# The v stage of a two-layer decoder: row sums moved and split between engines, last outputs one by one, result stored in pieces

## The diff under test

Four things, in both layers except the last:

1. In iteration 1 the first group of picks is weighed and its row 0 added in the third tile, rows 1 and 2 in the fourth, row 3 after the iteration. The rest of the first four iterations is written out; the loop begins at its second round.
2. The last group of picks is weighed after iteration 30, ahead of iteration 31. Its four rows are no longer added by DVE: GpSimd multiplies each by its value and sums them into `rest` (in the space of `misc` that held the scatter's offsets and gates), and DVE adds `rest` to x after the second of its six adds.
3. TensorE does the last two tiles together: banks 0 to 2 of tile 126, then, when tile 127 is ready, banks 0 to 2 of tile 127, then for banks 3 to 5 tile 126 and tile 127, counting `ended` after each bank. DVE counts its adds in `settled`.
4. In layer 1, SP stores x by token tiles as they are settled: the first, the last (gathered) one, the second, and the third in two halves. `finish` is left out.

```diff
-        self.counts = {"added": HK, "weighed": HK // 4, ... "ended": 2 * TD,
+        self.counts = {"added": HK - 4, "weighed": HK // 4, ... "ended": 2 * TD,
+                       "rest": 1, "settled": 2 * TD + 1,
...
+        rest = misc[:, 0:2, :].rearrange("p n t -> p (n t)")
+        stored = k.sig("out_stored")
... SyncE, at its end
+            if out is not None:
+                for n, (t, cols) in ((1, (0, slice(0, D))), (2, (TD, slice(0, D))), (4, (1, slice(0, D))),
+                                     (5, (2, slice(0, 512))), (6, (2, slice(512, D)))):
+                    sp.wait_ge(s_["settled"].sem, s_["settled"].done(n))
+                    sp.dma_start(out[t * P:(t + 1) * P, cols], x[:, t, cols]).then_inc(stored.sem, 16)
+                sp.wait_ge(stored.sem, stored.base + 5 * 16)
... TensorE; output(par, a, o) is the three matmuls of one bank
+            def last_products(g, par):
+                pe.wait_ge(v_lo.sem, g * GT + v_lo.done(0))
+                pe.wait_ge(weighted.sem, g * GT + weighted.done(0))
+                for o in range(NO // 2):
+                    output(par, 0, o)
+                pe.wait_ge(v_lo.sem, g * GT + v_lo.done(1))
+                pe.wait_ge(weighted.sem, g * GT + weighted.done(1))
+                for o in range(NO):
+                    if o >= NO // 2:
+                        output(par, 0, o)
+                    output(par, 1, o, final=True).then_inc(s_["ended"].sem, 1)
...
-            products(NG - 1, 1, final=True)
+            last_products(NG - 1, 1)
... GpSimd, at its end
+            pool.wait_ge(s_["weighed"].sem, s_["weighed"].done(HK // 4 - 1))
+            for j in range(HK - 4, HK):
+                b = j % NV
+                pool.wait_ge(ga.v_in[b].sem, ga.v_in[b].base + 16 * (j // NV + 1))
+                if j == HK - 4:
+                    pool.tensor_scalar(rest, gv[:, b, :], gz[:, j:j + 1], None, ALU.mult)
+                else:
+                    pool.tensor_scalar(gv[:, b, :], gv[:, b, :], gz[:, j:j + 1], None, ALU.mult)
+                    pool.drain()
+                    last = pool.tensor_tensor(rest, rest, gv[:, b, :], ALU.add)
+            last.then_inc(s_["rest"].sem, 1)
... VectorE
-            def iteration(i, rows):
+            def iteration(i, rows, places=((0,), (1,), (2,), (3,))):
...
-                        if q == 0:
-                            weigh(*rows)
-                        add_row(*rows, q)
+                        for r in places[q]:
+                            if r == 0:
+                                weigh(*rows)
+                            add_row(*rows, r)
...
-            with dve.Fori(0, NI // 4 - 1) as i:
+            iteration(1, (0, 0), places=((), (), (0,), (1, 2)))
+            add_row(0, 0, 3)
+            for half in range(1, 4):
+                iteration(half + 1, (half, half))
+            with dve.Fori(1, NI // 4 - 1) as i:
                 for half in range(4):
                     iteration(i * 4 + (half + 1), (i * 4 + half, half))
             for half in range(3):
                 iteration(NI - 3 + half, (NI - 4 + half, half))
-            weigh(NI - 1, 3)
-            for q in range(4):
-                add_row(NI - 1, 3, q)
+                if half == 1:
+                    weigh(NI - 1, 3)
             for o in range(NO):
...
-                dve.tensor_tensor(part, part, psy[:, o, :], ALU.add)
+                dve.tensor_tensor(part, part, psy[:, o, :], ALU.add).then_inc(s_["settled"].sem, 1)
+                if o == 1:
+                    dve.wait_ge(s_["rest"].sem, s_["rest"].done(0))
+                    dve.tensor_tensor(x[:, TD, :], x[:, TD, :], rest, ALU.add).then_inc(s_["settled"].sem, 1)
```

More of the change, by code:

```diff
@@ L1691, in __init__ @@
         self.scattered = [k.sig(f"ga_scattered{t}") for t in range(TD)]
-        self.counts = {"added": HK, "weighed": HK // 4, "mul": NK, "ah": NK, "ended": 2 * TD,
+        self.counts = {"added": HK - 4, "weighed": HK // 4, "mul": NK, "ah": NK, "ended": 2 * TD,
+                       "rest": 1, "settled": 2 * TD + 1,
                        "early_mul": 2 * GT, "early_ah": 2 * GT, "early": 2 * GT, "early_gates": 2 * 16}
@@ L1768, in reduced_angles, with peer @@
     return dve.tensor_scalar(out, out, pi, -pi, ALU.min, ALU.max)
-def peer(k, l, x, up, ga, misc, wq, wq_loaded, zmat, gmat, to, gates, rope):
+def peer(k, l, x, up, ga, misc, wq, wq_loaded, zmat, gmat, to, gates, rope, out):
     nc = k.nc
@@ L1968, in _, with output, products @@
                     up.product(pe, i * GT + (G0 + a), a)
-            def products(g, par, final=False):
+            def output(par, a, o, final=False):
+                t, h = o // 2, o % 2
+                cols, toks = slice(h * 512, (h + 1) * 512), slice(t * P, (t + 1) * P)
+                for m, (w, v) in enumerate(((ah, vh), (ah, vl), (al, vh))):
+                    last = pe.matmul(psy[:, o, :], w[:, par, a, toks], v[:, par, a, cols], start=False, stop=(final and m == 2))
+                return last
+            def products(g, par):
                 for a in range(GT):
@@ L1974, in products @@
                     for o in range(NO):
[L1975 to L1983, removed]
+                        last = output(par, a, o)
+                    last.then_inc(summed.sem, 1)
+            def last_products(g, par):
[9 more added lines that the diff above has]
+                    output(par, 1, o, final=True).then_inc(s_["ended"].sem, 1)
             def outputs(tile, some):
@@ L2445, in peer @@
         s.passed(NK)
-    summed.passed(NK - 1)
+    summed.passed(NK - GT)
+    if out is not None:
+        stored.passed(5 * 16)
     ga.passed()
@@ L2465, in early, with products @@
             self.up.first(sp, a)
-    def products(self, x, zmat, gmat, rope=None):
+    def products(self, x, zmat, gmat, rope=None, out=None):
         k, l, up, ga = self.k, self.l, self.up, self.ga
@@ L2472, in products @@
             up.ps = k.ps(c, f"up_ps{l}", [P, GT, 512])
-            peer(k, l, x, up, ga, self.misc, self.wq, self.wq_loaded, zmat, gmat, to, gates, rope)
+            peer(k, l, x, up, ga, self.misc, self.wq, self.wq_loaded, zmat, gmat, to, gates, rope, out)
             up.finished()
@@ L2525, in build @@
                 if stop >= 4:
-                    pe1.products(x, zmat, gmat)
-        finish()
+                    pe1.products(x, zmat, gmat, out=out)
+        if stop < 4:
+            finish()
 def chunks_T(w):
```

## The program it belongs to

```python
u = u_tab[e]                                              # e: (tokens, 8, 16) expert numbers
act = jax.nn.gelu(jnp.einsum('td,thkd->thk', xc, u)) * g
return jnp.einsum('thk,thkd->td', act, v_tab[e])          # added to x
```

## Where the time went without the edit

| | |
|---|---|
| median of three runs | 3343.83 us (3343.42 to 3347.0) |
| profiled execution, span | 3344.6 us (the page gives no other time for it) |
| TensorE matmuls | busy 3219.3 us, 96% of the span |
| VectorE | 2016.2 us, 60% |
| ScalarE | 1241.8 us, 37% |
| GpSimd | 1887.9 us, 56% |
| DRAM read and written | 559.79 MB and 119.93 MB |
| first gathered rows, layer 0 | 1079.58 us from the span's start |
| v stage of layer 0, last add | ends at 1592.44 us |
| v stage of layer 1, last add | ends at 3337.34 us |

### One profiled run, no edit

The page is one execution under the profiler, slowest core; times in us unless marked ns, Lnnn a source line. Parts: engine busy times, 40 slices in busy tenths (PEclk is TensorE's granted clock), DMA queues, the critical chain, the costliest instruction groups (busy, mean ns, idle before and its releaser), DMA issues. The chain is left out here.

```text
span 3344.6 us, 47584 instructions
## 1 busy us (share of the span) xinstructions
PE 3219.3 (96%) x14970; PEld 2608.2 (78%) x14970; DVE 2016.2 (60%) x4092; ACT 1241.8 (37%) x1869; POOL 1887.9 (56%) x1317
## 2 busy tenths in 40 slices
PE   8879999999998999999899989999999999999998
PEld 6568888888886888888665668888888887888887
DVE  4556676752223888888536646576742224888887
ACT  3543333334443333333425643333332223333333
POOL 0004888888887565554000005888888886555553
PEclk9989999999999999999898999999999999999999
DMA  5914565666667999998418105565666668999997
GB/s 188 330 53 127 119 148 118 132 149 145 141 148 215 351 354 348 356 355 300 128 27 304 49 35 124 120 147 118 137 143 147 145 143 261 349 351 347 356 355 279
DMA packets 398468, 680.88 MB, mean 204 GB/s; under 512 B 145072, under 2 KB 239280, under 8 KB 398128
## 3 DMA queue, kind: packets, MB, share of 16 engines
q1 hardware_dynamic: 218032, 519.89, 45.8%
q0 software_dynamic: 155648, 134.82, 19.8%
q10 hardware_dynamic: 24704, 25.17, 2.2%
HBM read 559.79 MB, written 119.93 MB: 203 GB/s over the span
## 5 line engine op out<-in xcount | busy, mean ns | idle before, releaser
L1714 POOL DMA_INDIRECT gate_matrix<-pe_misc x768 | 1287.3, 1676 | 434.4 <-issue 233.6
L405 PE MATMUL up_ps<-up_hhi,up_hi 128*128 128x512 f32 x2048 | 798.1, 390 | 0.0
L405 PE MATMUL up_ps<-up_hlo,up_hi 128*128 128x512 f32 x2048 | 796.8, 389 | 0.0
L405 PE MATMUL up_ps<-up_hhi,up_lo 128*128 128x512 f32 x2048 | 796.7, 389 | 0.0
L396 DVE TENSOR_TENSOR up_lo<-up_raw,up_hi 128x1024 fp32r<-128x1024 f32 x256 | 314.0, 1227 | 755.6 <-ACT up_hi L392 682.3
L1978 PE MATMUL ex_psy<-ex_vh,ex_ah 128*128 128x512 f32 x1488 | 581.2, 391 | 18.5 <-DVE ex_al L2396 17.0
L1978 PE MATMUL ex_psy<-ex_vl,ex_ah 128*128 128x512 f32 x1488 | 579.8, 390 | 0.6 <-issue 0.6
L1978 PE MATMUL ex_psy<-ex_vh,ex_al 128*128 128x512 f32 x1488 | 579.4, 389 | 0.0
L1724 POOL DMA_INDIRECT ex_gv<-in_v,ga_at x256 | 260.9, 1019 | 356.3 <-DVE x_sb L2355 344.6
L405 PEld LDWEIGHTS up_ps<-up_hhi,up_lo 128*128 128x128 f32 x2048 | 384.5, 188 | 79.9
L405 PEld LDWEIGHTS up_ps<-up_hlo,up_hi 128*128 128x128 f32 x2048 | 384.6, 188 | 79.2
(11 more groups left out here) (365 smaller groups left out, 3793.2 us busy)
## 6 DMA issues: line engine op xcount, KB each, us to landing
up_raw<-in_uT SPq DMA_DIRECT2D x256, 512.0 KB
ro_wq<-in_v SPq DMA_DIRECT2D x256, 512.0 KB
gelu<-up_z SPq DMA_DIRECT2D x256, 256.0 KB
pe_misc<-gelu SPq DMA_DIRECT2D x256, 192.0 KB
ex_gm<-gate_matrix SPq DMA_DIRECT2D x124, 384.0 KB
gate_matrix<-ga_at ACTq DMA_DIRECT2D x8, 3072.0 KB, 12.4
gate_matrix<-ga_at SPq DMA_DIRECT2D x8, 3072.0 KB, 23.1
ro_wq<-in_peer_wq SPq DMA_DIRECT2D x32, 512.0 KB
```

What stands on the lines that cost most here:

```text
L405: last = pe.matmul(self.ps[:, a, :], w[:, a, dc, :], h[:, dc, :], start=(dc == 0 and m == 0), stop=(dc == DC - 1 and m == 2))
L1714: pool.indirect_dma_start(place, bass.IndirectOffsetOnAxis(ap=to[:, j:j + 1], axis=0), gates[:, j:j + 1], None, compute_op=ALU.add).then_i ...
```

## A guess before measuring

TensorE, 96% busy, was taken to bound the kernel. Layer 0 start -5, layer 1 start +1.5, layer 0 end +10.2, layer 1 end +5.6: +12.3 on 3343.8 gives 3356.1 us; own range 3348 to 3368, whole range 3332 to 3364.

## On the chip

New time over old: 1.0046, so close to no change.

The changed kernel takes 3358.73 us (median of 5 runs), the kernel before 3343.83: a ratio of 1.0046, 95% interval 1.0034 to 1.0058, 14.9 us slower. A second series gave 3356.48 against 3342.94 (1.0041, 1.0025 to 1.0057). The profiled run is the fastest of its five; its span is 3351.3 us, 6.7 more than before.

A forecast was written before the change was run, and what follows sets the result against it.

The forecast's parts named there:

- Start: First rows summed later at the v stage's start: layer 0 gains 5 us, layer 1 loses 1.5.
- Weighing: Last rows weighed before the last four tiles: DVE waits, TensorE holes of 1.55 us (layer 1) and 2.0 (layer 0).
- Store: End of layer 1: only 256 KB stay behind the last add, 2.5 us plus 0.26 to the issue.
- GpSimd: Last four rows on GpSimd: seven instructions, 10.2 us a layer (6.3 to 16.5), all delaying DVE's last tiles.
- outputs one by one: At each layer's end one add of 0.61 us follows TensorE's last matmul instead of six.
- the exclusion: Shared SBUF port: GpSimd cannot read during DVE's two-SBUF-input instructions; assumed that GpSimd's seven hold DVE likewise.
- DVE always goes first: Rival at the layer ends: GpSimd works its 10.2 us behind DVE's last tile; 3350.5 us, chance 0.09.
- What was said to show it: Profile signs: start hole 7 us, DVE waiting about 4, DVE holes of 1 to 2, TensorE holes of 3 to 7.
- its own test: Last four tiles: forecast wrong if DVE's tiles keep 3.5 us beside GpSimd, or the weighing does not stand.
- DVE is not held by GpSimd: Rival at the layer ends: the port serves both or GpSimd fits DVE's waits; 3336.1 us, chance 0.40.

The follow-up runs named there:

- experiment 1: The first group's rows summed later, from tile 6 on, alone on the kernel before: 3338.77 us against 3342.94, 0.9987.
- after: The changed kernel with all four parts, against the kernel before: 3358.73 us against 3343.83, 1.0046.
- experiment 8: The changed kernel without GpSimd's sum, DVE adding the last rows, but with the early weighing kept: 3335.14 us against 3342.40 for the kernel before, 0.9985.
- experiment 11: The store by token tiles alone, on the kernel before: 3339.22 us against 3344.12, 0.9990.
- experiment 4: The changed kernel run once more, unchanged: 3356.48 us against 3342.94 for the kernel before.
- experiment 2: The changed kernel without GpSimd's sum and the early weighing; DVE adds the last four rows: 3335.44 us against 3342.94 for the kernel before, 0.9978.
- experiment 7: The changed kernel with a one-column addition and a drain on GpSimd ahead of the last 16 pairs of gathers: 3351.46 us.
- experiment 9: The changed kernel with semaphores in place of drains between GpSimd's multiplications and additions: 3352.99 us against 3344.12 for the kernel before.

## Looking back

### Why the prediction came out right in its time, point by point

- **Start.** Forecast -5 + 1.5; measured -4.2 (experiment 1). Holes and slow matmuls of the forecast kind follow the start, but the traces don't show how they add up to the 4.2: the stage of layer 0 is no shorter there by what can be told. That the clock changes nothing was too simple: here it is at the 1.2 GHz level as TensorE resumes, for 13 matmuls where before it was 8. The difference is about 1 us.
- **Weighing.** Forecast a wait of some 4 us and holes of 1.55 and 2.0; measured 3.17 and 3.21 us in after, and holes of 1.53 and 1.94 in experiment 8. By itself it costs the end nothing that can be told. The forecast added it in full; the intervals exclude neither.
- **Store.** Forecast 2.75 us from last add to the end instead of 7.3; measured 3.3 in after (3348.01 to 3351.3), and 4.9 us gained in experiment 11.
- **GpSimd.** Of the sum of +12.3, start and store are -3.5 and -4.5, so the rest, GpSimd's sum, the weighing and the outputs one by one, stands for 12.3 + 3.5 + 4.5 = 20.3 us. The sum and the weighing cost 21.0 (experiment 4 less 2), and the outputs gained nothing by themselves. From the weighing to the end of the last add the forecast had 31.2 us in each layer; after has 33.1 in each (3314.91 to 3348.01, 1562.90 to 1596.04). The size is right, and the way to it is wrong. The step that failed is "I take the exclusion to hold the other way too: each of GpSimd's seven holds DVE", which put DVE's last low half at 3340.4. It was done at 3330.46: two multiplications held DVE for 0.84 and 0.69 us, and then the drain, which I had given no price, kept GpSimd still for 7.59 us while DVE finished. My durations were short too: 1.07 and 1.97 us forecast, 2.84 and 2.34 alone, so that GpSimd needs 18.4 + 7.6 us in each layer where I had 10.2. So the path ran over GpSimd's sum, as in the rival "DVE always goes first", and not over DVE and TensorE; but nobody went first. That rival's 3350.5 was too low by the same durations and the same drain. In the forecast two errors met and nearly cancelled: GpSimd 15.8 us too quick, and its work laid wholly into DVE's path. That the time came out right is luck.
- **What was said to show it.** The hole at the start: 4.14, and 3.7 to 6.8 in the other runs that start so, for 7. DVE's wait: seen. DVE's tiles held by each GpSimd instruction: two of seven. Holes of 3 to 7 us in TensorE: none, but 2.04 and 0.52 in layer 1, 0.54 and 0.51 in layer 0. The end under 3 us after the last store's issue: 3.3 (3348.04 to 3351.3). By its own test, DVE's tiles keeping 3.5 us, the forecast is half refuted: from 3314.99 on they took 4.37, 4.13, 3.44 and 3.53.
- **"DVE is not held by GpSimd"**, the other side, is refuted by experiments 7 and 9: where an addition meets DVE, DVE stands for 2.2 us.
- **Outputs one by one** gained nothing by themselves in the runs without GpSimd's sum, for DVE is late there.

The Trainium skill's "GPSIMD Engine Reference", "Performance versus the Vector engine", on which the forecast worked out 2.25 us for an addition, fits the trace better than the 1.97 that I took: it took 2.34. The Trainium skill's "SBUF — State Buffer", "SBUF: two separate sides", gives the pair of ports to one side for a whole instruction. The trace agrees for additions: one of 2.34 us alone held DVE for 2.19. It differs for multiplications, and there the measurement decides: one of 2.84 us alone held DVE for 0.69 to 0.84 only, and DVE then ran instructions with two SBUF inputs beside it (the low half at 3323.02 in after, while the multiplication ran until 3323.75).

### What to carry to other kernels

Before work goes to an engine that has just issued many gathers, look at what orders its instructions: here the first drain behind all the gathers of a layer cost 7.6 us, and a semaphore in its place 0.1. Work moved off a busy engine pays only if the receiver is done before its result is wanted; GpSimd needs 18.4 us for rows that DVE adds in 5.4. And where a gap ends just as another engine falls idle, hold that engine back or take its work away before calling it the cause.

### What the runs showed of the hardware that was not expected

- A multiplication by a column of scalars on GpSimd, one tensor read, takes longer than an addition with two: 2.84 against 2.34 us for 128x1024.
- A drain on GpSimd behind gathers costs 2.1 to 10.8 us, behind nothing new 0.15.
- DVE held by GpSimd shows in the profile as a longer instruction (2.74 for 0.55), not as idle time: it is found by comparing durations of the same line.
